# Reordering the mixer stage of a two-layer hybrid decoder trunk: the kk-a product ahead of the key turning, the fourth pair's maxima behind the second level's update, the third and fourth pairs' turns apart

### What is the reference?

```
q_nope, q_rope, k_nope, k_rope = rms_norm(...)            # k_norm scales k_nope
s = q_nope.k_nope + q_rope.k_rope  (8 heads, 256 tokens, causal)
p = softmax(s);  out = p @ v

# RWKV-7, 8 heads of 64
k  = k * (1 + (a - 1) * k_a);  bonus = sum(r * k * r_k) * v
sa = state . (-kk_t)
state = state * w_t + sa (kk_t * a_t)^T + v_t k_t^T
y_t = state . r_t
```

### Which lines change?

It puts instructions in another order on PE, DVE and ACT, and adds or removes no arithmetic. POOL's and SyncE's lists stay.

```
 # ACT
                 softmax(2)
-                softmax(3)
-                gt_out(2)
                 probs_out(0)
                 probs_out(1)
+                gt_out(2)
                 probs_out(2)
-                probs_out(3)
+                softmax(3)
                 mix_out(0)
                 gt_out(3)
+                probs_out(3)
                 mix_out(1)
 # DVE; score_max is split into score_add (the mask) and score_max (the rest)
                 k_sums(0)
-                vs(tt(rw_k, rw_k, rw_e_b, MUL), "rw_ab_done", ev)
-                k_norm(0)
                 dve.wait_ge(S("rw_bonus_mm"), ev)
                 vs(tt(rw_bonus..., bank(2, 2), rw_v..., MUL), "rw_bonus_done", ev)
+                k_norm(0)
                 k_sums(1)
...
+                vs(tt(rw_k, rw_k, rw_e_b, MUL), "rw_ab_done", ev)
                 k_norm(1)
                 product(1, mab, 2, "strict_lo")
+                score_add(0)
                 score_max(0)
                 level(0)
+                score_add(1)
                 score_max(1)
                 probs(0)
+                score_add(2)
                 score_max(2)
+                score_add(3)
                 probs(1)
-                score_max(3)
                 level(1)
                 probs(2)
+                score_max(3)
+                level(2)
                 probs(3)
-                level(2)
                 mix_lo(0)
                 mix_lo(1)
+                level(3)
                 product(2, mak_t, 4, "strict_up")
-                level(3)
 # PE
-                k_turn(0)
                 pe.wait_ge(S("rw_bonus_done"), ev)
                 product(rw_kk, rw_a, 2)
+                k_turn(0)
...
                 level_g(2)
+                p_turn(2)
                 level_x(2)
-                p_turn(2)
-                p_turn(3)
                 mix(0)
                 level_g(3)
+                p_turn(3)
+                level_x(3)
                 mix(1)
                 pe.wait_ge(S("rw_ab_done"), ev)
                 pe.wait_ge(S("mla_mix_lo"), 2 * l + 1)
                 product(rw_k, rw_kk, 4)
-                level_x(3)
+                level_g(4)
                 pe.wait_ge(S("mla_mix_lo"), 2 * ev)
                 product(rw_k, rw_r, 6)
-                level_g(4)
```

More of the change, by code:

```diff
@@ L1167, in _, with score_add @@
                 parts = ((0, slice(0, 128), 128), (8, slice(128, 384), 256))
-                def score_max(p):
+                def score_add(p):
                     h2, b0 = slice(2 * p, 2 * p + 2), 4 + 2 * (p % 2)
@@ L1173, in score_max @@
                        "mla_s_read", 4 * l + p + 1)
+                def score_max(p):
+                    h2 = slice(2 * p, 2 * p + 2)
                     for off, cols, n in parts:
```

### Where does the old version spend its time?

One profiled execution on the slowest core, in us unless ns is written; L12 is line 12 of the kernel. 1 busy time (PEld: TensorE's weight loads), 2 busy tenths in 40 slices (PEclk: granted clock), 3 DMA queues, 4 the chain that ended last, 5 costly groups with the idle time before them and its releaser, 6 DMA issues.

```text
span 2363.7 us, 34262 instructions
## 1 busy us (share of the span) xinstructions
PE 2333.2 (99%) x13929; PEld 1934.8 (82%) x13929; DVE 1332.0 (56%) x1420; ACT 1090.5 (46%) x1336; POOL 56.9 (2%) x58
## 2 busy tenths in 40 slices
PE   8999999999999999999999999999999999999999
PEld 7888688888888888888888886888888888888887
DVE  5686676544545445445557857665454454454444
ACT  6554644444443344444445546454444433444443
POOL 0000210000000000000000002100000000000000
PEclk9999999999999999999999999999999999999999
DMA  7453304555555555555554532045555555555554
GB/s 297 165 185 130 118 16 165 194 181 194 190 182 196 194 190 186 194 185 188 190 186 153 194 116 99 21 162 189 186 193 193 181 195 196 192 184 194 188 187 141
DMA packets 59524, 407.11 MB, mean 172 GB/s; under 512 B 6609, under 2 KB 6705, under 8 KB 13201
## 3 DMA queue, kind: packets, MB, share of 16 engines
q1 hardware_dynamic: 58720, 401.66, 47.7%
q0 software_dynamic: 688, 3.78, 0.5%
HBM read 403.32 MB, written 2.10 MB: 172 GB/s over the span
## 4 chain that ended last, share of the span: by engine, by line
PE 94%; DVE 5%; issue 1%; ACT 0%; DMA 0%; SPq 0%; DVEq 0%; ACTq 0%
PE psum L1451 28%; PE psum L1453 28%; PE psum L1452 28%; PE psum L1645 2%; PE psum L1740 2%; PE psum L1895 1%; PE psum L1982 1%; PE psum L1546 1%; PE psum L1485 1%; DVE arena L1192 1%; DMA x<-x_in_dram 0%; PE psum L1721 0%; DVE small L1175 0%; DVE arena L1266 0%; DVE arena L1172 0%
## 5 line engine op out<-in xcount | busy, mean ns | idle before, releaser
L874 DVE TENSOR_TENSOR w_lo<-raw,w_hi 128x1024 fp32r<-128x1024 f32 (+2 forms) x752 | 901.6, 1205 | 848.3 <-ACT w_hi L449 841.4
L449 ACT ACTIVATE w_hi<-raw 128x1024 fp32r<-128x1024 f32 (+2 forms) x752 | 782.0, 1044 | 1082.7 <-PE psum L1453 1081.1
L1451 PE MATMUL psum<-w_hi,hT_hi 128*128 128x512 f32 (+2 forms) x2128 | 821.7, 386 | 2.8 <-DVE w_lo L874 2.8
L1453 PE MATMUL psum<-w_hi,hT_lo 128*128 128x512 f32 (+2 forms) x2128 | 816.5, 384 | 0.0
L1452 PE MATMUL psum<-w_lo,hT_hi 128*128 128x512 f32 (+2 forms) x2128 | 816.3, 384 | 0.0
L1451 PEld LDWEIGHTS psum<-w_hi,hT_hi 128*128 128x128 f32 x2128 | 399.7, 188 | 81.3 <-DVE w_lo L874 2.4
L1453 PEld LDWEIGHTS psum<-w_hi,hT_lo 128*128 128x128 f32 x2128 | 399.6, 188 | 78.4
L1452 PEld LDWEIGHTS psum<-w_lo,hT_hi 128*128 128x128 f32 x2128 | 399.8, 188 | 76.5
L1451 PE MATMUL psum<-w_hi,act_hi 128*128 128x512 f32 x872 | 340.4, 390 | 0.0
L1453 PE MATMUL psum<-w_hi,act_lo 128*128 128x512 f32 x872 | 339.4, 389 | 0.0
L1452 PE MATMUL psum<-w_lo,act_hi 128*128 128x512 f32 x872 | 339.3, 389 | 0.0
(11 more groups left out here) (318 smaller groups left out, 1206.3 us busy)
## 6 DMA issues: line engine op xcount, KB each, us to landing
raw<-stream_dram SPq DMA_DIRECT2D x360, 1024.0 KB, 4.8
raw<-stream_dram SPq DMA_DIRECT2D x16, 512.0 KB, 3.7
raw<-stream_dram SPq DMA_DIRECT2D x8, 768.0 KB, 4.3
raw<-stream_dram SPq DMA_DIRECT2D x8, 640.0 KB, 3.8
x<-x_in_dram SPq DMA_DIRECT2D x4, 512.0 KB, 9.3
lor<-lora_dram POOLq DMA_DIRECT2D x2, 832.0 KB, 10.4
con<-consts_dram POOLq DMA_DIRECT2D x1, 1648.0 KB, 11.9
out_dram<-x SPq DMA_DIRECT2D x3, 512.0 KB, 7.2
```

The costliest lines, as they stand in the source:

```text
L449: nc.scalar.activation(w_hi[:, q % HALF_RING, 0:2 * w], raw[:, j % 4, hf * 2 * w:(hf + 1) * 2 * w], ACT.Copy).then_inc(hi_done, 1)
L874: tt(w_lo[:, q % HALF_RING, 0:2 * w], raw[:, j % 4, hf * 2 * w:(hf + 1) * 2 * w], w_hi[:, q % HALF_RING, 0:2 * w].bitcast(F32), SUB).then_ ...
L1451: mm(o, a_hi, w_hi[:, r, cols], start=(k == 0), stop=False)
L1453: last = mm(o, a_lo, w_hi[:, r, cols], start=False, stop=(k == n_k - 1))
```

### How long did it take before?

| | us |
|---|---|
| median of 3 runs | 2365.76 (2363.69 to 2367.86) |
| the profiled execution's own time | 2365.51 |
| its span in the trace | 2363.7 |
| PE busy | 2333.2 |
| DVE busy | 1332.0 |
| ACT busy | 1090.5 |
| POOL busy | 56.9 |

### What was expected?

PE, busy 99% of the span, was taken as the bound, with some 8 us per layer to win. Profiled 2365.51 - 0.9 + 2.8 (low clock) = 2367.4; with the median 0.25 above, 2367.5 was said; range 2362.0 to 2371.5.

### Did it help?

The kernel needs nearly the same time, 0.19% more.

The changed kernel takes 2370.16 us (median of 12 runs, 2367.32 to 2373.2), the kernel before, on the same chip, 2365.59 (12 runs, 2361.64 to 2367.86): ratio 1.0019, 95% interval [1.001, 1.0028]. The forecast of 2367.5 was 2.7 us too low; the range held the time. The profiled execution took 2367.32, the fastest of the twelve, with a span of 2365.5. All lines of the second half of the program have moved by 2 to 7: the `level` helper's L1740 is now L1747, L1749 is L1756, L1895 is L1902.

The account below looks back on a forecast made before the run.

Parts of the forecast that it names:

- The head: Start of the mixer stage, first layer: product starts without a gap, rotary turns 4.4 us earlier, mab 2.9 us earlier.
- Rival (d): Head of the stage: its gain reaches the end, 4.4 us per layer, low clock not paid again: 2356.5; chance 0.03.
- Up to the third level: From mab to the second level's second subtraction, first layer: DVE sets the pace, a further 1.64 us saved.
- T: End of the second level's second subtraction on DVE, first layer: forecast at 312.9, 4.6 us earlier than before.
- rival (b): POOL's mask meets probs(0), 2.2 us slower per layer: 2369.7 for one layer, 2371.9 for both; chance 0.13.
- the deciding 8.96: Start of the last probs(0) scaling, in us after mab; POOL's mask, forecast at 9.06, must not come before it.
- The tail: From the third level on, first layer: new waits before p_turn(2) and in level_g(4) make it 3.9 us longer.
- rival (c): probs(2) gets free of POOL's mask, saving 2.1 us per layer and 1.4 of low clock: 2360.5; chance 0.07.
- The clock: PE's clock falls at the 3.2 us gap before p_turn(2) in both layers: +2.8 us together.
- one low stretch each at the price of before, 1.4 us: Behind the gap before p_turn(2), each of two layers pays one low-clock stretch of 1.4 us: +2.8.
- nothing else in the stage is: No gap in the mixer stage but the 3.2 us one is as long as the two that led to low clock.
- the idle sum: Both mixer stages without the new low clock: -0.6 us in the first layer, -0.3 in the second, together -0.9.

Follow-up runs that it names:

- the filled gap: Changed kernel plus 46 idle matmuls on PE between level_g(2) and p_turn(2), filling the wait for probs(2): 2364.89 us, ratio 0.9996 to the kernel before.
- the repeated run: The changed kernel measured once more with no edit, beside the kernel before: 2369.86 us, ratio 1.0017.

### Why was the prediction right, and where it was not?

The two parts are separate, as four kernels in a square show:

| us | tail as before | middle and tail changed | cost |
|---|---|---|---|
| head as before | 2365.6 | 2375.3 | +9.7 |
| head changed | 2360.8 | 2370.2 | +9.4 |
| the head's change | -4.8 | -5.1 | |

**The head: right.** No gap before the product; new gaps of 0.42, 0.52, 0.31 where 0.4, 0.5, 0.3 stood; `mab` at 296.56 for 296.5. That DVE is late next, so that of 4.4 us only 2.9 is passed on, held. The bonus took 1.22 and not 2.27. Rival (d), the head's gain of 9 us reaching the end, is out: the head alone gave 4.5.

**Up to the third level: right.** T came at 312.99 for 312.9, and `probs(0)` at 1.01. The margin that rival (b) hangs on was as small as forecast: POOL's mask starts 305.61 - 296.56 = 9.05 us behind `mab`, 0.09 behind the deciding 8.96. It was not seen to meet it in any of the fourteen profiles.

**The tail: right in each wait.** 3.04 for 3.2, 1.30 and 0.68 for 1.4 and 0.8; `level_x(4)` at 343.16 for 343.4, low clock included. The collision stayed, and the kernel with the mask held back shows that 2.1 of the 3.04 us is its price; rival (c) is thereby shown as a mechanism and out as a forecast. One term was left out: behind `level_x(4)` the chunk loop now waits 1.42 us for VectorE, where the trace of before has 0.24 behind an issue gap of 0.56:

```profile
344.79 0.50 PE L1895 MATMUL psum<-gain,arena 64*64 64x64 f32 x10 [0.56 <-issue]
345.53 0.68 PE L1895 MATMUL psum<-gain,arena 64*64 64x64 f32 x16 [0.24 <-DVEq L1283]
```

With the issue stalls this loop's gaps are 4.3 us in two layers for 3.3 before. The three waits forecast as 3.2, 1.4 and 0.8 came out shorter by 0.4 in each layer, which nearly makes up for it. The profiled execution took 2367.32 for a forecast 2367.4, and that close a hit is in part luck.

**The clock: right at the long gaps, wrong in the count.** The step that failed is "one low stretch each at the price of before, 1.4 us", with "nothing else in the stage is" as its ground, and behind it the reading that the median lies 0.25 us above the profiled execution. The profiled execution fits it: it has one low stretch in each layer. In the first `level_x(2)` loses 3.60 - 2.08 = 1.5 us, in the second it loses 1.2 and `mix(0)` another 0.3, so the price is 1.5 each, and 2367.32 - 3.0 = 2364.3 is left without any low clock. Forecast were 2364.6 for that: the idle sum was right. (The prediction read 1.2 us for the low stretch in the first layer of before; the rotary turns behind the product lose another 0.3, so it was 1.5 there too.) But this execution was the fastest of twelve. The median lies 5.9 us above 2364.3, and the forecast had 2.8 for it. Most executions have a mean clock of 0.997, which is four low pieces where a profile shows it; four at 1.5 are 6 us. So the number of low stretches was wrong, about four and not two, and that is the miss of 2.7. (A smaller slip: 2367.4 and 0.25 make 2367.7, where 2367.5 was said.)

The 2364.3 is an estimate. A second one comes from the fastest run of the kernel with the fourth level moved and the mask held back, 2355.3 at a mean clock of 1.000, plus the idle that these moves took (4.0 and 4.2): 2363.5. A third comes from the two executions with the filled gap at a mean clock of 1.000, 2361.8, plus the 1.8 of issue stalls that they lack: 2363.6. By these the clock term is 6.6 to 6.7, so it is known to about 1 us.

What made it larger is that the clock falls at more places than the one long gap. `p_turn(2)` moved back leaves 1.19 and 0.90, and 1.30 + 0.68 later, and the low level lasts 6.8 us in either layer. The filled gap leaves it behind `level_g(4)` and in the chunk loop. Closing either place alone won more than its idle (6.3 for 4.0 with the fourth level moved, 7.2 for 4.2 with the mask held back). Both together won 14.6 for 8.2. The prediction drew a line between gaps of 1.2 us and 3 us from one window at 1.00; that one window was too little. The profiled kernels have twelve gaps of 2.8 to 3.2 us, and the low level came within or behind eleven of them; one of 2.83 us left the clock up. It also came behind shorter waits, of 1.30 and 0.68 us, of 1.18 and 0.90, and of 1.42 or 1.06 in the chunk loop, and stayed away from waits of the same lengths in other executions. The Trainium skill, page "TensorE: Matmul & The Clock Gate", section "Why this matters for your kernels", names long idle gaps between bursts as what brings the half rate back; the trace agrees for the eleven, and the short waits go beyond it.

**What stays open.** The executions at 2370 us were not profiled themselves: that they hold about four low stretches and not two is inferred from their mean clock of 0.997, which in the kernel with `p_turn(2)` moved back goes with four, and from the repeated run, whose low time in the second layer was twice as long. Why one execution of a kernel gets a low stretch and the next does not, no run shows. And the 4.5 us of clock in the filled kernels is not cleanly apart from the code's position: matmuls that fill a gap also shift the issue stalls, and a kernel with the shift alone was not tried.

### What carries over to other kernels?

Moving work on one engine's list can move idle time rather than remove it: here the head's order removed some, and the tail's put more elsewhere. Follow the list of the engine that is late (here VectorE) to the end before booking a gain, and look there for a short reorder like the fourth level's, which turned a loss into a gain. Where a wait is one operation stretched beside GpSimd, hold GpSimd back instead of building around the stretch. Take the mean clock of all executions, not of the profiled one, before pricing what idle gaps do to it, and do not trust a short gap to leave the clock alone because one window shows it at 1.00.

### What did the runs show of the hardware that was not expected?

- The low clock level came back behind waits of 1.30 and 0.68 us, for 6.8 us at a stretch, in both layers of one execution. The changed kernel had mean clocks from 0.996 to 0.999 and a spread of 5.9 us in twelve executions, while the kernel with both places closed (0.96 and 1.42 us left) stayed within 2.3 in five. And one gap of 2.83 us left the clock at 1.00.
- A low piece of 3.4 us on busy products cost 1.5 us (1.52 and 1.53 in the changed kernel's profile, 5.50 - 3.95 = 1.55 behind `level_g(4)` with the gap filled).
- VectorE beside GpSimd's mask: four TENSOR_SCALAR took 3.09 against 1.01 us, and a pair of SCALAR_TENSOR_TENSOR on 128x2 elements 1.91 or 1.46 against 0.23 (1.91 in the kernel with early level update, 1.46 with the mask held back).
- Issue stalls of TensorE in the chunk loop, 1.4 to 2.8 us in all kernels without added matmuls, were absent in all three that had 48 or 92 of them per layer ahead of `p_turn(2)`.
